# Block one attention: rows of the softmax scaled on VectorE and turned with the identity, or turned by a diagonal of reciprocals

## What was changed

`inverse_of` names two 128x512 places in the tile `X`, one for even and one for odd quads. VectorE writes four 128x128 diagonals of reciprocals there, in one tensor_tensor of the identity with the reciprocals, and leaves the exponentials as they are. TensorE multiplies each 128x128 piece of exponentials, as weights, with the diagonal of its tile instead of turning it with the identity.

```diff
+        inverse_of = [X[:, 2 + n, :].rearrange("p (r e) -> p r e", r=4) for n in range(2)]
@@ TensorE, turn(j)
                             for r in range(4):
-                                mm = pe.transpose(turn_bank(n_turned + j)[:, r * P:(r + 1) * P], tiles[:, r, j * P:(j + 1) * P], ident[:])
+                                mm = pe.matmul(turn_bank(n_turned + j)[:, r * P:(r + 1) * P], tiles[:, r, j * P:(j + 1) * P],
+                                               inverse_of[(i - 1) % 2][:, place_of(r), :], start=True, stop=True)
@@ VectorE, after the reciprocals
-                        for r in range(4):
-                            tile, s = prob[:, i % 2, r, 0:n], at + place_of(r)
-                            scaled_row = dve.tensor_scalar(tile, tile, stats[:, 2, s:s + 1], None, ALU.mult)
-                        scaled_row.then_inc(p_ready, c.one("p_ready"))
+                        dve.tensor_tensor(inverse_of[i % 2], wide(ident[:], 4),
+                                          stats[:, 2, four].unsqueeze(2).broadcast_to([P, 4, P]),
+                                          ALU.mult).then_inc(p_ready, c.one("p_ready"))
```

## What the kernel has to compute

```python
def _window_attn(q, k, v, sink):
    ...
    probs = jax.nn.softmax(jnp.concatenate([scores, sink_b], axis=-1), axis=-1)[..., :-1]
    out = jnp.einsum('bnhgqj,bnjhd->bnqhgd', probs.astype(v.dtype), vb)

def _memory_attn(q, km, vm):
    scores = jnp.einsum('bshd,bmhd->bhsm', q, km).astype(jnp.float32) * (HEAD_DIM ** -0.5)
    probs = jax.nn.softmax(scores, axis=-1)
    out = jnp.einsum('bhsm,bmhd->bshd', probs.astype(vm.dtype), vm)
```

## Where the time went without the edit

| what | before |
|---|---|
| time, median of 3 (lowest to highest) | 4130.67 us (4130.37 to 4136.07) |
| the profiled execution: its own time; its span | 4136.05 us; 4134.0 us |
| PE busy (weight loads beside it) | 3755.6 us, 91% (2899.6 us, 70%) |
| DVE busy; ACT busy | 1998.7 us, 48%; 1281.3 us, 31% |
| mean granted TensorE clock | 0.948 |

### One profiled run, no edit

How to read it: one execution, slowest core, us unless ns; L and a number is a source line. 1 busy time by engine, 2 the same in 40 slices (tenths; PEclk the granted TensorE clock), 3 DMA queues, 4 the chain that set the end, 5 groups by cost and what they waited for, 6 DMA issues and landing times.

```text
span 4134.0 us, 45544 instructions
## 1 busy us (share of the span) xinstructions
PE 3755.6 (91%) x15907; PEld 2899.6 (70%) x15907; DVE 1998.7 (48%) x2657; ACT 1281.3 (31%) x1519; POOL 75.4 (2%) x65
## 2 busy tenths in 40 slices
PE   5878998777999799999789999989999978999998
PEld 4556886555888588777458878878877745887886
DVE  6535433645443344437954544334343795444433
ACT  3433222343222222224343322222222434332222
POOL 1000000100000000000000000000000000000000
PEclk8988999897999899999889999999999988999999
DMA  3112222111222122232103322222223210332221
GB/s 118 62 36 66 91 97 77 59 62 41 91 92 89 64 91 91 87 92 69 34 15 98 98 92 91 97 77 91 97 81 92 69 34 14 92 107 92 91 89 64
DMA packets 358385, 319.24 MB, mean 77 GB/s; under 512 B 11416, under 2 KB 353636, under 8 KB 358244
## 3 DMA queue, kind: packets, MB, share of 16 engines
q1 hardware_dynamic: 354036, 307.95, 23.7%
q0 software_dynamic: 2560, 8.26, 0.6%
q10 hardware_dynamic: 1648, 1.34, 0.1%
HBM read 315.40 MB, written 2.10 MB: 77 GB/s over the span
## 4 chain that ended last, share of the span: by engine, by line
issue 56%; PE 37%; DVE 4%; POOL 1%; ACT 1%; DMA 0%; DVEq 0%; ACTq 0%; POOLq 0%
PE products L631 33%; PE products L826 1%; POOL mean_sq L2207 1%; PE small L722 0%; DVE X L1754 0%; PE small L706 0%; DVE X L1521 0%; DVE w_lo L1497 0%; DVE conv L1989 0%; DVE xT L1625 0%; DVE a_lo L1545 0%; PE small L890 0%; PE small L674 0%; DMA X<-in_positions 0%; DMA sinks<-in_sink 0%
## 5 line engine op out<-in xcount | busy, mean ns | idle before, releaser
L631 PE MATMUL products<-a_hi,w_hi 128*128 128x512 f32 (+1 forms) x3152 | 1273.2, 404 | 101.0 <-DVE a_lo L1545 85.8
L631 PE MATMUL products<-a_lo,w_hi 128*128 128x512 f32 (+1 forms) x3152 | 1260.8, 400 | 0.0
L631 PE MATMUL products<-a_hi,w_lo 128*128 128x512 f32 (+1 forms) x3152 | 1259.4, 400 | 0.0
L1093 ACT ACTIVATE w_hi<-raw 128x2048 fp32r<-128x2048 f32 x314 | 601.5, 1916 | 1953.9 <-PE products L631 1953.8
L1497 DVE TENSOR_TENSOR w_lo<-raw,w_hi 128x2048 fp32r<-128x2048 f32 x314 | 718.6, 2289 | 666.6 <-ACT w_hi L1093 665.8
L631 PEld LDWEIGHTS products<-a_hi,w_hi 128*128 128x128 f32 (+1 forms) x3152 | 599.0, 190 | 275.2 <-DVE a_lo L1545 94.5
L631 PEld LDWEIGHTS products<-a_hi,w_lo 128*128 128x128 f32 (+1 forms) x3152 | 599.2, 190 | 148.8
L631 PEld LDWEIGHTS products<-a_lo,w_hi 128*128 128x128 f32 (+1 forms) x3152 | 599.7, 190 | 147.4 <-issue 2.9
L1512 DVE TENSOR_TENSOR X<-products,rs 128x1024 f32<-128x1024 f32 x170 | 207.0, 1218 | 880.7 <-PE products L631 879.6
L631 PE MATMUL products<-h_hi,w_hi 128*128 128x512 f32 x1056 | 420.6, 398 | 19.4 <-DVE w_lo L1497 19.4
L631 PE MATMUL products<-h_lo,w_hi 128*128 128x512 f32 x1056 | 420.2, 398 | 0.0
(11 more groups left out here) (322 smaller groups left out, 2927.5 us busy)
## 6 DMA issues: line engine op xcount, KB each, us to landing
raw<-in_ffn_w SPq DMA_DIRECT2D x240, 512.0 KB, 4.3
raw<-in_w_in SPq DMA_DIRECT2D x104, 512.0 KB, 4.2
raw<-in_w_ffn_in SPq DMA_DIRECT2D x88, 512.0 KB, 4.0
raw<-in_w_out SPq DMA_DIRECT2D x32, 512.0 KB, 4.1
raw<-in_w_ffn_out SPq DMA_DIRECT2D x32, 512.0 KB, 4.0
raw<-in_ffn_w SPq DMA_DIRECT2D x32, 384.0 KB, 3.6
raw<-in_w_ffn_out SPq DMA_DIRECT2D x16, 384.0 KB, 3.4
raw<-in_w_mem_kv SPq DMA_DIRECT2D x8, 512.0 KB, 4.0
```

The source lines that it names most:

```text
L631: mm = pe.matmul(G[pair][0:m, into + b, 0:n], w[:, s, at:at + m], x, start=(first or into > 0) and k == 0 and q == 0, stop=(last or ends) ...
L1093: act.activation(w_hi[:, s, :], raw[:, s, :], ACT.Copy).then_inc(hi_ready, 1)
```

## Forecast, written ahead of the run

TensorE, in fixed order with short waits on VectorE, was taken to bound block one's attention. Exposed turns add 7 us, VectorE gives back 2.6, so about 4.5 us slower: 4135 us, range 4128 to 4142.

## Measured

The kernel needs nearly the same time, 0.34% more.

| what | before | after |
|---|---|---|
| time, median of 6 runs each (lowest to highest) | 4131.48 us (4130.11 to 4136.07) | 4144.72 us (4144.29 to 4150.82) |
| ratio to before, with its 95% interval | | 1.0034 (1.0021 to 1.0046) |
| the profiled execution: its own time; its span | 4136.05 us; 4134.0 us | 4144.59 us; 4142.9 us |
| mean granted TensorE clock | 0.948 | 0.947 |

What follows compares the result with a forecast made beforehand.

Steps and rivals of the forecast that it cites:

- A true f32 product takes twice the records of a transpose: TensorE's turns in block one's attention: two matmul records per piece instead of one, 0.43 us more per turn of four pieces.
- The longer pairs of turns vanish in TensorE's waits: First nine quads turned: a pair's extra 0.86 us vanishes in waits for VectorE's read-out or before the value product.
- The third turns of the four wide quads: Block one's attention: the third turns of the four wide quads are exposed, costing 1.7 us a layer.
- The last three quads: End of each layer's attention: exposed pairs, partly covered by ScalarE's copies, cost an estimated 1.8 us a layer.
- VectorE gives back 1.3 us a layer: Before the two longest waits: one pass of 0.7 us replaces four scalings of 1.14 us, saving 2.6 us in all.
- Shorter waits could spare stretches at the lower clock: After some TensorE waits: two or three lower-clock stretches spared per layer, under 2 us each, giving 4128 us.
- The prediction's worst case: Block one's attention: pairs are not hidden and products wait on ScalarE's later copies, giving 4143 us.

## Looking back

### Why the prediction was wrong

It said 4135 us, within 4128 to 4142; the change took 4144.72 us, 13.2 us more than before. Two things made it slower, each by about half, measured alone. The first is TensorE's longer turns in the attention of block one: with them alone the kernel took 4138.75 us, 6.8 us more. The second is VectorE's relief, which was counted as a gain: with the scalings simply left out the kernel took 4138.81 us, 5.5 us more, and with the diagonals written in their place and read by nobody, 6.6 us more. The profile of the change shows both parts: it comes 5.6 us later than before to a piece of block two whose code it does not touch (1937 to 2150 us of before), and leaves that piece, in which the clock is lower, 10.8 us late.

Point by point:

- *A true f32 product takes twice the records of a transpose, 0.43 us more for a turn of four pieces.* Right, and a little small: a turn went from 0.66 to 1.16 us, a pair of turns from 1.09 to 2.05. The records here start about 0.12 us apart for 128 columns ((2.05 - 0.27) / 15, with 0.27 us for the last record), two to a product, 0.24 us; a product of the fp32r form, in which the halves of weights are stored, takes as long for 512 columns (two of them start at 139.10 and 139.34 us in the profile of the change). The Trainium skill, "FP8 and Floating Point Precision", section "TensorE Precision Notes", says that true FP32 makes four passes through the array; the trace agrees, with four times the time per column.
- *The longer pairs of turns vanish in TensorE's waits for the first nine of a layer's twelve quads.* This step failed for part of them: nothing was to show, and 1.3 us a layer did. In six intervals between the row maxima of one quad and the next the pair cost nothing. But between those of quads 4 and 5 it shows with 0.38 us, and between those of quads 8 and 9 with 0.91 us of 0.96. (The interval from 9 to 10 cannot be read, as it has a stretch at the lower clock in every profile.) From 8 to 9 the wait was not a fixed gap: the longer turn delays ScalarE's copies, these its exponentials (1.07 us behind the statistics instead of 0.15), these the next weights' high half, and this the row maxima that the wait ends with. What delays 4 to 5 stays open.
- *The third turns of the four wide quads cost 1.7 us a layer.* Nearly right: they show with 0.5 us each, 2.0 us.
- *The last three quads cost 1.8 us a layer, as ScalarE's copies cover a part.* Mis-sized: the copies carry the delay instead of covering it. The interval from quad 10 to 11 grew by 0.91 us, and the two pairs behind it show with 1.86 us, 2.8 us in all. So at the full clock the attention grew by 6.1 us a layer, where 3.5 were predicted: 2.8 with the change in the four memory quads, 3.3 with that in the eight window quads.
- *VectorE gives back 1.3 us a layer.* This step failed altogether. VectorE did become free earlier, but it was not the last: its next step needs weights that ScalarE prepares behind its exponentials. With the scalings left out it waited 1.31 us for them instead of 0.33, and the interval from the row maxima of quad 8 to those of quad 9 stayed at 7.94 us. With the longer turns alone the intervals were those of the whole change within 0.02 us.
- *Shorter waits could spare stretches at the lower clock.* They did, in the attention: length times one minus clock falls from 23 to 17 us over both layers, and with the products alone the clock there rises from 0.92 and 0.91 to 0.95. This is why the longer turns, some 12 us over both layers at the full clock, lengthened the attention by only 5.4 us in the change and 4.3 us alone. The Trainium skill, "TensorE: Matmul & The Clock Gate", Part 4, says that transposes do not count as busy for the clock gate as matmuls do. The rise agrees with it, but the waits became shorter as well, and no run here tells the two apart.
- *Not in the prediction at all:* the clock elsewhere. In the 100 us from 2060 to 2160 us, in block two, the granted clock was 0.81 in the kernels without any scalings and 0.88 in those with them, and also 0.88 in the change with its diagonal pass done twice, which took 4140.69 us. The piece of code around it took 213.1 to 213.3 us in the seven profiles at 0.88 and 218.4 to 218.6 us in the four at 0.81. Leaving out the scalings did not lengthen the attention of block one (273.0 us over both layers against 275.7): that kernel came 3.0 us early to the piece and left it 2.2 us late.

The prediction's worst case, 4143 us, comes near the time by luck. It had none of the pairs hidden, but six were in each layer, and it had nothing outside the attention, where about half of the loss lies.

What is shown: that the longer turns are on the path, and for quad 8 through which engines; that leaving out the scalings costs by itself, that writing diagonals in addition does not (4133.48 against 4133.26 us), nor a small extra step on VectorE (4131.48 against 4131.62); and where in block two the 5.2 us are lost. What stays open is how less work on VectorE in block one comes to a lower clock in block two 1,100 us later. A late arrival alone does not do it, as the change with its pass done twice came 7.05 us late and took 213.27 us for the piece, the change repeated 7.12 us late and 218.59. The link rests on one profile of each kernel and on the times, and in the next layer of block two the lengths do not follow the scalings: what runs from 3400 to 3529 us of before took 129.05 us there and 123.63 in the kernel with the reciprocals taken twice, both with their scalings, and 128.78 in the change. Whether doing the pass twice really wins back time is open too: its ratio, 1.0022 (1.0013 to 1.0031), overlaps that of the change repeated, 1.0027 (1.0018 to 1.0036).

### What to carry to other kernels

A wait swallows added work only if it does not itself depend on that work: follow the chain from the lengthened instruction through the other engines to the releaser of the wait before counting it as room. Before work on an engine is traded away as a gain, look at what that engine does next and who it waits for there; here VectorE only waited longer for ScalarE. A turn by a transpose in f32 took about half of a product's time here (1.09 against 2.05 us for eight pieces), so folding a scaling into the turn doubled TensorE's part to save the part of an engine that was not the last. To find where time is lost, compare when the same instruction starts in both profiles, not only the same stretch of time.

### What the hardware showed that was not expected

Taking work off an engine that was not the bottleneck made the whole program slower by 5.5 us (4138.81 against 4133.26 us), though the attention it was taken from was no longer (273.0 against 275.7 us), and the granted TensorE clock was lower in a far later stretch of unchanged code (0.81 against 0.88). So parts of a change need not add up: the memory quads alone cost 4.5 us and the window quads alone 1.7, all of it together 10.3 to 13.2. The loss in block two, 5.2 us, shows in the whole change and in neither part.
